# Turns inside the last block, products by operand pass, the reciprocal root as a power, and the convolution's gate b last

**Profile.** How to read it: one execution, slowest core, us unless ns; L and a number is a source line. 1 busy time by engine, 2 the same in 40 slices (tenths; PEclk the granted TensorE clock), 3 DMA queues, 4 the chain that set the end, 5 groups by cost and what they waited for, 6 DMA issues and landing times.

```text
span 2155.6 us, 23753 instructions
## 1 busy us (share of the span) xinstructions
PE 2041.6 (95%) x10061; PEld 1720.3 (80%) x10061; DVE 1044.4 (48%) x957; ACT 748.2 (35%) x866; POOL 158.5 (7%) x327
## 2 busy tenths in 40 slices
PE   6998989998999999999999699999989988999998
PEld 5777778877788888888887688888888768888886
DVE  3346467664543433356786543333453456333434
ACT  3343462425331322344545432231341234231323
POOL 1000033000000000031100300000030012000001
PEclk9999999999999999999999899999999989999999
DMA  4311212222232222222221233222213222223221
GB/s 173 98 50 49 78 40 78 66 92 78 88 118 97 95 93 94 95 86 86 67 83 57 80 100 98 98 97 93 94 60 105 78 98 88 98 98 98 97 98 59
DMA packets 98008, 188.46 MB, mean 87 GB/s; under 512 B 3982, under 2 KB 16288, under 8 KB 97920
## 3 DMA queue, kind: packets, MB, share of 16 engines
q1 hardware_dynamic: 93888, 176.17, 24.5%
q0 software_dynamic: 3744, 10.21, 1.7%
q10 hardware_dynamic: 288, 0.79, 0.1%
HBM read 184.01 MB, written 2.10 MB: 86 GB/s over the span
## 4 chain that ended last, share of the span: by engine, by line
PE 82%; DVE 9%; ACT 4%; issue 3%; POOL 1%; DMA 1%; SPq 0%; POOLq 0%; ACTq 0%; DVEq 0%
PE ps L709 47%; PE ps L852 8%; PE ps L735 6%; PE ps L721 5%; PE ps L685 4%; PE ps L1084 2%; PE ps L1090 1%; DVE a_lo L1858 1%; PE ps L956 1%; PE ps L1109 1%; ACT arena L1607 1%; PE ps L1233 1%; PE ps L1140 1%; DVE w_lo L1984 1%; PE ps L1043 1%
## 5 line engine op out<-in xcount | busy, mean ns | idle before, releaser
L1747 DVE TENSOR_TENSOR w_lo<-w_raw,w_hi 128x2048 fp32r<-128x2048 f32 x126 | 288.7, 2292 | 733.2 <-ACT w_hi L1282 733.1
L1282 ACT ACTIVATE w_hi<-w_raw 128x2048 fp32r<-128x2048 f32 x126 | 241.2, 1915 | 830.1 <-PE ps L709 687.2
L709 PE MATMUL ps<-a_hi,w_hi 128*128 128x512 f32 x928 | 361.1, 389 | 0.0
L709 PE MATMUL ps<-a_lo,w_hi 128*128 128x512 f32 x928 | 361.1, 389 | 0.0
L709 PE MATMUL ps<-a_hi,w_lo 128*128 128x512 f32 x928 | 361.0, 389 | 0.0
L709 PE MATMUL ps<-w_hi,h_hi 128*128 128x512 f32 x592 | 232.8, 393 | 10.3 <-DVE h_lo L1791 6.8
L709 PE MATMUL ps<-w_lo,h_hi 128*128 128x512 f32 x592 | 232.4, 393 | 0.0
L709 PE MATMUL ps<-w_hi,h_lo 128*128 128x512 f32 x592 | 232.2, 392 | 0.0
L709 PEld LDWEIGHTS ps<-a_hi,w_lo 128*128 128x128 f32 x928 | 174.2, 188 | 36.3
L709 PEld LDWEIGHTS ps<-a_lo,w_hi 128*128 128x128 f32 x928 | 174.2, 188 | 36.0
L709 PEld LDWEIGHTS ps<-a_hi,w_hi 128*128 128x128 f32 x928 | 174.2, 188 | 35.8
(11 more groups left out here) (348 smaller groups left out, 3539.1 us busy)
## 6 DMA issues: line engine op xcount, KB each, us to landing
w_raw<-in_w_ff SPq DMA_DIRECT2D x32, 1024.0 KB, 5.1
w_raw<-in_mlp_w_up SPq DMA_DIRECT2D x32, 1024.0 KB, 5.3
w_raw<-in_mlp_w_down SPq DMA_DIRECT2D x32, 1024.0 KB, 5.1
w_raw<-in_w_in SPq DMA_DIRECT2D x26, 1024.0 KB, 5.1
w_raw<-in_attn_w_qkv SPq DMA_DIRECT2D x12, 1024.0 KB, 5.1
w_raw<-in_conv_w_in SPq DMA_DIRECT2D x12, 1024.0 KB, 5.1
w_raw<-in_w_proj_gla SPq DMA_DIRECT2D x4, 1024.0 KB, 5.1
w_raw<-in_w_out SPq DMA_DIRECT2D x4, 1024.0 KB, 5.0
```

The lines of the kernel that those rows point to most:

```text
L709: last = mm(ps[:, bank0 + j], left, right, start=(k == 0 and x == 0), stop=(k == QUAD * quads - 1 and x == 2), skip_group_check=halves)
L1282: nc.scalar.activation(w_hi[:, s], w_raw[:, s], ACT.Copy).then_inc(hi_ready, 1)
L1747: tt(w_lo[:, s], w_raw[:, s], w_hi[:, s].bitcast(F32), ALU.subtract).then_inc(lo_ready, 1)
```

**Old kernel.**

| what | value |
| --- | --- |
| median of 3 runs | 2157.82 us |
| profiled execution, its own time | 2157.36 us |
| its span in the trace | 2155.6 us |
| mean granted TensorE clock | 0.974 |
| TensorE matmul (PE) busy | 2041.6 us, 95% |
| TensorE weight load (PEld) busy | 1720.3 us, 80% |
| VectorE (DVE) busy | 1044.4 us, 48% |
| ScalarE (ACT) busy | 748.2 us, 35% |
| GpSimd (POOL) busy | 158.5 us, 7% |
| TensorE's share of the chain that ended last | 82% |
| VectorE's and ScalarE's share of it | 9% and 4% |

**Task.**

```python
def rmsnorm(x, g):
    xf = x.astype(jnp.float32)
    y = xf * lax.rsqrt(jnp.mean(xf * xf, axis=-1, keepdims=True) + EPS)
    return (y * g.astype(jnp.float32)).astype(x.dtype)

def first_block(x, ...):
    h = rms_norm(x, norm_mix[layer])
    proj = h @ w_in[layer]
    ...                                   # two attentions, mixed by gates
    x = x + mix @ w_out[layer]
    h2 = rms_norm(x, norm_mlp[layer])
    x = x + jnp.square(jax.nn.relu(h2 @ w_ff1[layer])) @ w_ff2[layer]
    return rms_norm(x, norm_final)

def short_conv(x, w_in, conv_w, w_out):
    h = x @ w_in
    b_gate = h[..., :CONV_DIM]
    c_gate = h[..., CONV_DIM:2 * CONV_DIM]
    u = c_gate * h[..., 2 * CONV_DIM:]
    up = jnp.pad(u, ((0, 0), (CONV_WIDTH - 1, 0), (0, 0)))
    y = (conv_w[0] * up[:, 0:S] + conv_w[1] * up[:, 1:S + 1] + conv_w[2] * up[:, 2:S + 2])
    return (b_gate * y) @ w_out

def second_block(x, ...):
    for i in range(DEPTH_2):              # 2: differential attention, then short_conv
        h = rmsnorm(x, norm_mixer_pre[i])
        m = diff_attention(h, ...) if i % N_MIXERS == 0 else short_conv(h, ...)
        x = x + rmsnorm(m, norm_mixer_post[i])
        h = rmsnorm(x, norm_mlp_pre[i])
        x = x + rmsnorm(sq_relu_mlp(h, mlp_w_up[i], mlp_w_down[i]), norm_mlp_post[i])
    return x
```

**Modification.** The root becomes one addition and one power on GpSimd, and the sum of squares carries its factor 1/1024 in the scale of the square. The turns of tiles 0 and 1 move into the last block of the product before, around the two halves of its last tile, and the banks that turns use are laid out anew for that. `begin` multiplies by one operand pair after another (`half_pass`, and `pair_pass` for the attention's pairs), each pass waiting only for the parts that it reads, with the turns of tiles 2 and 3 between passes. ScalarE's and VectorE's orders in a junction change with it. In the convolution the blocks come in the order c, c, u, u, b, b; the taps follow blocks 2 and 3. In the attention five pieces of projection instead of four stand ahead of the first scores, and two instead of three in the first round.

```diff
 def tile_bank(name, i, half):
-    return (4 * (after_block[name] % 2) + 2 * i + half) % 8
+    if name == "h":
+        return 2 * i + half
+    own, other = 4 * (after_block[name] % 2), 4 * ((after_block[name] + 1) % 2)
+    return (other, own + 2, other, other + 2)[i] + half
...
 # sync: order of the convolution's blocks
-stream("conv_in", cols(w["conv_w_in_2"][0]))
+p = ph["conv_in"]
+for blk in range(p.blocks):
+    load(p, blk, blk % 2, cols(w["conv_w_in_2"][0], D if blk < 4 else -2 * D))
...
 # gpsimd
 def refine(name, n, i):
     pool.wait_ge(sumsq_ready, stat_count(name, n, i))
-    v, y, t, r, ss = (z[n % 2][:, i:i + 1] for z in (var, guess0, newton, rstd, sumsq))
-    pstep(nc.gpsimd.tensor_scalar(v, ss, 1.0 / D, EPS, ALU.mult, ALU.add))
-    pool.wait_ge(guess_ready, stat_count(name, n, i))
-    pstep(nc.gpsimd.tensor_tensor(t, y, y, ALU.mult))
-    pstep(nc.gpsimd.tensor_tensor(t, t, v, ALU.mult))
-    pstep(nc.gpsimd.tensor_scalar(t, t, -0.5, 1.5, ALU.mult, ALU.add))
-    nc.gpsimd.tensor_tensor(r, t, y, ALU.mult).then_inc(rstd_ready, 1)
+    v = var[n % 2][:, i:i + 1]
+    pstep(nc.gpsimd.tensor_scalar(v, sumsq[n % 2][:, i:i + 1], EPS, None, ALU.add))
+    nc.gpsimd.tensor_tensor(rstd[n % 2][:, i:i + 1], v, minus_half, ALU.pow).then_inc(rstd_ready, 1)
...
 # tensor: end of ordered_block(p, blk, u, hi, lo, name)
 tile(2, 1).then_inc(tile_done, 1)
-tile(3, 1).then_inc(quad_done, 1)
+if name == "out":
+    tile(3, 1).then_inc(quad_done, 1)
+    return
+turn_tile(name, 0)
+tile(3, 1, range(0, 2))
+turn_tile(name, 1)
+tile(3, 1, range(2, 4)).then_inc(quad_done, 1)
...
+def half_pass(s, qi, bank0, half, x, js=range(4)):
+    left, right = ((w_hi, a_hi), (w_hi, a_lo), (w_lo, a_hi))[x]
+    ts_ = slice(SEQ // 2 * half, SEQ // 2 * (half + 1))
+    for j in js:
+        for a in range(QUAD):
+            last = mm(ps[:, bank0 + j, ts_], left[:, s, a, P * j:P * (j + 1)], right[:, QUAD * qi + a, ts_],
+                      start=(half == 0 and qi == 0 and a == 0 and x == 0), stop=False, skip_group_check=True)
+    return last
...
 # tensor: begin(name, p)
-pe.wait_ge(banks_free, after_block[name] - 1)
-turn_tile(name, 0)
-turn_tile(name, 1)
+s0, s1 = slot_of(p, 0, 0), slot_of(p, 0, 1)
+pe.wait_ge(hi_ready, p.q + 1)
+pe.wait_ge(turned_hi, turn_base[name] + 4)
+half_pass(s0, 0, bank0, 0, 0, (0, 1))
 pe.wait_ge(turned_lo, turn_base[name] + 4)
-for qi in range(2):
-    pe.wait_ge(lo_ready, p.q + qi + 1)
-    multiply_half(a_hi, a_lo, slot_of(p, 0, qi), bank0, 0, qi=qi)
+half_pass(s0, 0, bank0, 0, 0, (2, 3))
+half_pass(s0, 0, bank0, 0, 1)
+pe.wait_ge(lo_ready, p.q + 1)
+half_pass(s0, 0, bank0, 0, 2)
+pe.wait_ge(hi_ready, p.q + 2)
+half_pass(s1, 1, bank0, 0, 0)
+half_pass(s1, 1, bank0, 0, 1)
+pe.wait_ge(banks_free, after_block[name])
 turn_tile(name, 2)
+pe.wait_ge(lo_ready, p.q + 2)
+half_pass(s1, 1, bank0, 0, 2)
 turn_tile(name, 3)
+pe.wait_ge(turned_hi, turn_base[name] + 8)
+half_pass(s0, 0, bank0, 1, 0)
 pe.wait_ge(turned_lo, turn_base[name] + 8)
-for qi in range(2):
-    multiply_half(a_hi, a_lo, slot_of(p, 0, qi), bank0, 1, qi=qi).then_inc(quad_done, 1)
+half_pass(s0, 0, bank0, 1, 1)
+half_pass(s0, 0, bank0, 1, 2).then_inc(quad_done, 1)
+for x in range(3):
+    last = half_pass(s1, 1, bank0, 1, x)
+last.then_inc(quad_done, 1)
...
 # tensor: behind the attention's output product (w_o)
-for j in range(TT):
-    last = rest(1, j, (6, 7) if j < TT - 1 else (4, 5, 6, 7))
-    last.then_inc(tile_done if j < TT - 1 else quad_done, 1)
+rest(1, 0, (6, 7)).then_inc(tile_done, 1)
+rest(1, 1, (6, 7)).then_inc(tile_done, 1)
+rest(1, 2, (6, 7)).then_inc(tile_done, 1)
+rest(1, 3, (4, 5, 6, 7)).then_inc(quad_done, 1)
+turn_tile("h_mlp1", 0)
+turn_tile("h_mlp1", 1)
 begin("h_mlp1", ph["mlp1"])
...
 # scalar
 def square(name, n, i, src):
-    nc.scalar.activation(junk, src[:, i], ACT.Square, accum_out=ss).then_inc(sumsq_ready, 1)
-    act.wait_ge(sumsq_ready, count)
-    step(nc.scalar.activation(lv, ss, ACT.Ln, bias=eps_col, scale=1.0 / D))
-    nc.scalar.activation(y, lv, ACT.Exp, scale=-0.5).then_inc(guess_ready, 1)
+    nc.scalar.activation(junk, src[:, i], ACT.Square, scale=D ** -0.5,
+                         accum_out=sumsq[n % 2][:, i:i + 1]).then_inc(sumsq_ready, 1)
...
 # scalar: junction, with a turn behind it
 moved(0)
 moved(1)
-if both:
+if add is not None:
     added(0)
+    added(1)
 mid_split()
-if both:
-    added(1)
-if turn_ is not None:
-    high(name, 0)
-    high(name, 1)
+high(name, 0)
 moved(2)
+high(name, 1)
 last_split()
 moved(3)
...
 # vector: junction, with a turn behind it
 scaled(name, turn_, 0)
-mid_split()
 scaled(name, turn_, 1)
 moved(2)
-moved(3)
+mid_split()
 low(name, 0)
 low(name, 1)
+moved(3)
 added(2)
-last_split()
 added(3)
 scaled(name, turn_, 2)
+last_split()
 scaled(name, turn_, 3)
...
 # vector: convolution, blocks 2 and 3 (taps), then 4 and 5 (gate b)
-    tt(qk[:, k], qk[:, k], y_, ALU.mult).then_inc(chunk_f32, 1)
-    lo_chunk(4 + 32 + k + 1, qk[:, k], h_hi[:, k], h_lo[:, k])
...
+    else:
+        for a in range(4):
+            tt(qk[:, g + a], ps[:, bank0 + a], qk[:, 8 + g + a], ALU.mult).then_inc(chunk_f32, 1)
+        nc.vector.memset(small[:, 244 + blk:245 + blk], 0.0).then_inc(banks_free, 1)
+        for a in range(4):
+            k = g + a
+            lo_chunk(4 + 32 + k + 1, qk[:, k], h_hi[:, k], h_lo[:, k])
```

More of the change, by code:

```diff
@@ L243, in build @@
             [small[:, 170 + 8 * n + 4 * u:174 + 8 * n + 4 * u] for u in range(2)] for n in range(6))
-        eps_col = small[:, 0:1]
+        minus_half = small[:, 0:1]
         gss, gvar, grs0, grs1, grstd = (small[:, 20 + 16 * n:36 + 16 * n] for n in range(5))
@@ L274, in build @@
         sumsq_ready = sem("sumsq_ready")
-        guess_ready = sem("guess_ready")
         act_step = sem("act_step")
@@ L286, in build @@
         tile_out = sem("tile_out")
-        eps_set = sem("eps_set")
         pool_step = sem("pool_step")
@@ L545, in refine_tiles @@
                                 refine(name, n, i)
-            nc.gpsimd.memset(eps_col, EPS).then_inc(eps_set, 1)
+            pstep(nc.gpsimd.memset(minus_half, -0.5))
             dma(tmp[:, 0:P], w["shape_consts"][:, K_CAUSAL:K_CAUSAL + P]).then_inc(consts_in, 16)
@@ L642, in _, with gemm @@
             mm = nc.tensor.matmul
-            def gemm(name, operand, token_major, waits=None, ordered=False, begun=False):
+            def gemm(name, operand, token_major, waits=None, ordered=None, begun=False):
                 p = ph[name]
@@ L652, in one @@
                     if ordered and blk == 1:
-                        return ordered_block(p, blk, u, hi, lo)
+                        return ordered_block(p, blk, u, hi, lo, ordered)
                     blk_no = p.b + blk
@@ L669, in gemm, with ordered_block @@
                         one(blk + u, u)
-            def ordered_block(p, blk, u, hi, lo):
+            def ordered_block(p, blk, u, hi, lo, name):
                 bank0 = 4 * ((p.b + u) % 2)
@@ L676, in ordered_block, with tile @@
                 pe.wait_ge(lo_ready, n + 1)
-                def tile(j, qi):
+                def tile(j, qi, part=range(QUAD)):
                     s = slot_of(p, u, qi)
                     js = slice(P * j, P * (j + 1))
-                    for a in range(QUAD):
+                    for a in part:
                         k = QUAD * qi + a
@@ L777, in begin, with mlp @@
                 bank0 = 4 * (p.b % 2)
-                pe.wait_ge(banks_free, after_block[name] - 1)
-                turn_tile(name, 0)
-                turn_tile(name, 1)
+                s0, s1 = slot_of(p, 0, 0), slot_of(p, 0, 1)
+                pe.wait_ge(hi_ready, p.q + 1)
+                pe.wait_ge(turned_hi, turn_base[name] + 4)
+                half_pass(s0, 0, bank0, 0, 0, (0, 1))
                 pe.wait_ge(turned_lo, turn_base[name] + 4)
-                for qi in range(2):
-                    pe.wait_ge(lo_ready, p.q + qi + 1)
-                    multiply_half(a_hi, a_lo, slot_of(p, 0, qi), bank0, 0, qi=qi)
+                half_pass(s0, 0, bank0, 0, 0, (2, 3))
[6 more added lines that the diff above has]
+                pe.wait_ge(banks_free, after_block[name])
                 turn_tile(name, 2)
+                pe.wait_ge(lo_ready, p.q + 2)
+                half_pass(s1, 1, bank0, 0, 2)
                 turn_tile(name, 3)
+                pe.wait_ge(turned_hi, turn_base[name] + 8)
+                half_pass(s0, 0, bank0, 1, 0)
                 pe.wait_ge(turned_lo, turn_base[name] + 8)
-                for qi in range(2):
-                    multiply_half(a_hi, a_lo, slot_of(p, 0, qi), bank0, 1, qi=qi).then_inc(quad_done, 1)
+                half_pass(s0, 0, bank0, 1, 1)
[3 more added lines that the diff above has]
+                last.then_inc(quad_done, 1)
             A, H = (a_hi, a_lo), (h_hi, h_lo)
-            def mlp(name, turned_name, chunks):
+            def mlp(name, following, chunks):
                 p = ph[name]
@@ L802, in rounds @@
```

(100 more changed lines are left out.)

**Estimate beforehand.** TensorE, busy for 95% of the span, was taken as the bound, so only its idle time and slow stretches could be won. Gains of 8+8+3+4.5+6+1+1.5+9 = 41 us gave 2,117 us, range 2,104 to 2,135.

**Outcome.** Run time went down by 2.3%.

The kernel after took 2107.57 us (median of 4 runs, 2106.74 to 2110.67), beside 2156.41 us for the kernel before (median of 4): a ratio of 0.9769, with a 95% interval of 0.9741 to 0.9798. The profiled execution after took 2110.67 us, with a span of 2108.5 us where it was 2155.6 us, so the two traces differ by 47.1 us.

What follows compares the result with a forecast made beforehand.

Steps and rivals of the forecast that it cites:

- the convolution at 9 us: Convolution: computing gate b last removes the 6 us wait and about 3 us of slow products, 9 us in all.
- The root at about 1 us: Scaling in the junctions: two GpSimd steps replace five of GpSimd and two of ScalarE, guessed at about 1 us together.
- slow power of 6 us: GpSimd's power in the roots: at 6 us each adds about 85 us, time near 2,200 us; slower was given 0.04.
- 8 us each before and after the convolution: The two junctions around the convolution: early turns and high-only passes covering the low parts' making save 8 us each.
- The first MLP's: Junction of the first MLP: 3 us less expected.
- the pairs: Junction behind the first MLP, with pair passes: 4.5 us less expected.
- the attention output: Junction behind the attention output: turns stay behind its products; two shorter roots, passes and clock give 6 us.
- The end: End of the kernel: 1.5 us less expected.
- The 1 us at the start: Start of the kernel: 1 us less expected.

**Why the prediction was right, and which of its terms missed.**

**What made the kernel faster.** Two things, and both mainly spare TensorE waits for low parts. Some 16 us are the convolution's order: put alone into the kernel before, it brought 2155.35 to 2139.32 us. Some 28.5 us are the five junctions (the places between two products where the stream is normed), whose time fell from 287.78 to 259.27 us, and there the passes by operand are what the rest depends on: with the passes alone undone the kernel after rose from 2107.57 to 2141.82 us, and its junctions to more than they were before, 292.57 us.

**The direction and the size.** The forecast was 41 us less, 2117 us; measured were 48.8 us less by the medians (47.1 between the traces), 3.6 us above the lower end of the range of 2104 to 2135 us. Against the 47.1 us the sum was 6 us short: the convolution gave 6.5 us more, the attention 1.6 us for which the sum had no term, and the misses of the other terms come to 2.0 us the other way. The argument that only TensorE's idle and slow stretches could be won held: of the 47.1 us, 28.6 are idle time and 18.5 are the same 10061 products in less busy time.

**The step that failed: the convolution at 9 us.** It gave 15.5 us in the trace and 16.0 alone. The sum counted the wait of 6.06 us for the last low part and 3.1 us of slow products behind it, and left out an earlier wait in the same place. TensorE's timeline of the kernel before shows both:

```profile
1726.51 0.76 PE L709 MATMUL ps<-w_hi,h_hi 128*128 128x512 f32 x1 [3.55 <-DVE w_lo L1747]
1746.22 0.77 PE L709 MATMUL ps<-w_hi,h_hi 128*128 128x512 f32 x1 [6.06 <-DVE h_lo L1791]
```

There TensorE waited 3.55 us for the low part of the weights. Their split stands behind the taps and roundings in the orders of both engines: ScalarE made the high part only from 1722.19 us, right behind its last rounding, which waits for VectorE's taps, and VectorE the low part from 1724.12 us. From 1726.51 us to the next wait at 1746.22 - 6.06 = 1740.16 us, 48 products took 13.65 us, not 10.88, and behind the second wait 13.99. So 3.55 + 2.77 + 6.06 + 3.11 = 15.5 us.

**The root at about 1 us.** Two GpSimd steps were guessed at 1 us together. They take a mean of 0.68 and 0.89 us, 1.57 us together, and the power itself never under 0.57 us, where the products of the old root took 0.19 us undisturbed; the old root's five GpSimd steps took a mean of 1.89 us. The feared slow power of 6 us did not come: the longest took 2.46 us. With the old root put back alone the kernel took 2119.90 us, 12.3 more, so the shorter root still counts: with it no turn before the convolution waits for a scaled tile, without it one waits 1.11 us. But the prediction let the shorter root alone bring the first turns into the block, and gave the new orders of ScalarE and VectorE no term. With the old orders alone put back the second tile's turn waits 1.76 us inside the block, and the kernel took 2121.50 us, 13.9 more: the orders were needed as much as the root.

**The junctions.** Expected were 8 us each before and after the convolution, measured 6.8 and 6.7. In the one before it TensorE was idle for 6.3 us and is now for 2.7, most of it in waits for low parts (1.16 us), weights (0.54) and the second pair's high parts (0.74). The remaining 3.3 us of the gain are products at a higher granted clock, 1.00 where it was 0.91. Some of that is chance: with only the convolution's order changed, the same old junction ran at 0.97 and took 56.57 us, not 59.13. The first MLP's gave 3.2 us (expected 3), the pairs 6.0 (4.5), the attention output 5.8 (6). The end gave 0.5 us where 1.5 were expected: its last root still takes 1.9 us, as the addition was stretched to 1.26 us. The 1 us at the start proves nothing: the mark that closes it lies at 506.49 us, before at 507.48, and in the other runs anywhere between 504.08 and 507.64.

**What the parts are worth together.** The terms are not independent. Undone one at a time, passes cost 34 us, the orders of ScalarE and VectorE 14, the root 12, the turns' place 6: 66 us, more than twice the 28.5 us that the junctions gained. With root and turns new but passes and orders old, the kernel took 2142.85 us, no better than the 2139.32 us of the convolution alone. Turns inside the block, with the split still ahead of the second tile's scaling, only move a wait into the block. With all but the orders new the junctions took 272.03 us, so more than half of their gain comes without the orders; without the passes none of it comes. Whether the passes alone, in the kernel before, would bring most of the gain was not tried. The 1.6 us of the attention, whose pieces of projection were shifted too, have no run of their own; its stretch took 211.49 us in the kernel after, 208.05 to 209.94 in the five other kernels with the shift and 213.08 and 212.92 in the two without, so the shift probably gains something, which no run shows by itself.

**What to carry to other kernels.**

Where a product is made of parts that become ready at different times, order the passes by what is ready, and place the other engines' work by the pass that needs it. The second half alone can be worth nothing: without the passes the kernel took 2141.82 us with the new orders of the other engines and 2142.85 with the old. When a wait is priced, add the products behind it that run at a lower clock (here 2.8 and 3.1 us behind waits of 3.55 and 6.06 us), and look for a second wait that the same busy engines cause. A change made of parts that need one another can't be priced by adding them: undo them one at a time, and once together.

**What the runs showed of the hardware.**

A GpSimd step on 128x1 elements can be held until a VectorE instruction on two SBUF operands is done. VectorE's timeline of the kernel after, then GpSimd's:

```profile
1550.22 1.23 DVE L1925 TENSOR_TENSOR x_tm<-x_tm,y_tm 128x1024 f32<-128x1024 f32 x1
...
1553.54 1.23 DVE L1925 TENSOR_TENSOR x_tm<-x_tm,y_tm 128x1024 f32<-128x1024 f32 x1
```

```profile
1547.55 0.22 POOL L535 TENSOR_SCALAR small<-small 128x1 f32<-128x1 f32 x1 [327.26 <-ACT qk L1382]
1547.86 0.57 POOL L536 TENSOR_TENSOR small<-small 128x1 f32<-128x1 f32 x1
1550.27 1.26 POOL L535 TENSOR_SCALAR small<-small 128x1 f32<-128x1 f32 x1 [1.84 <-ACT qk L1382]
...
1553.66 1.52 POOL L536 TENSOR_TENSOR small<-small 128x1 f32<-128x1 f32 x1
```

The addition takes 0.22 us with VectorE idle, but 1.26 us when it begins inside VectorE's addition, and it ends 0.08 us after that one (1551.53 and 1551.45 us). The power takes 0.57 us, and 1.52 us under the second. In this junction six more additions begin inside a VectorE instruction, and each ends 0.07 to 0.09 us after it. So a root's time depends on what VectorE does beside it: its two steps take 0.22 + 0.57 = 0.79 us undisturbed, and 1.57 us on average. The Trainium skill ("GPSIMD Engine Reference", section "8. Key points") says that GpSimd shares its SBUF interfaces with VectorE and contends with its instructions on two SBUF inputs; these rows agree.

The same waits need not cost the same afterwards. In the junction ahead of the convolution, two traces of the same instructions begin with waits of 1.91 and 2.50 us in the same places (a third took 1.90 and 1.69 us); the mean granted clock was 0.91 in the kernel before and 0.97 where only the convolution's order was changed, and TensorE was busy for 52.83 and 50.48 us.
